# Layer 1 attention: scores as 64-row products of head pairs, and P.V with one mask and a difference of values

**Profiler page.** How to read it: one execution, slowest core, us unless ns; L and a number is a source line. 1 busy time by engine, 2 the same in 40 slices (tenths; PEclk the granted TensorE clock), 3 DMA queues, 4 the chain that set the end, 5 groups by cost and what they waited for, 6 DMA issues and landing times.

```text
span 1539.0 us, 29713 instructions; the slowest of 8 cores (1524.0 to 1539.0 us)
## 1 busy us (share of the span) xinstructions
PE 1428.0 (93%) x8324; PEld 718.5 (47%) x8400; DVE 856.7 (56%) x1597; ACT 703.0 (46%) x1398; POOL 565.1 (37%) x943
## 2 busy tenths in 40 slices
PE   3999999999999999999999999879787999999884
PEld 2454444444444445646555444434434455455442
DVE  3355554653653653545555445247555777776774
ACT  4243442442443343424334323256554777677762
POOL 2421231231331331413223231144636566566454
PEclk9999999999999999999999999899998999999987
DMA  9994432441542432634242382368697676776532
GB/s 179 169 185 83 124 48 49 131 56 49 130 56 55 124 42 58 140 58 103 49 124 39 86 142 81 119 195 164 138 150 155 171 175 163 190 177 150 158 96 83
DMA packets 161576, 178.63 MB, mean 116 GB/s; under 512 B 115480, under 2 KB 125432, under 8 KB 157704
## 3 DMA queue, kind: packets, MB, share of 16 engines
q1 hardware_dynamic: 152776, 134.90, 33.7%
q0 software_dynamic: 8208, 41.42, 17.8%
q10 hardware_dynamic: 432, 0.41, 0.1%
HBM read 122.27 MB, written 67.78 MB: 123 GB/s over the span
## 4 chain that ended last, share of the span: by engine, by line
PE 75%; issue 6%; DVE 6%; DMA 5%; ACT 4%; POOL 3%; SPq 2%; DVEq 0%; ACTq 0%; POOLq 0%
PE ps L646 39%; PE ps L726 14%; PE ps L742 11%; PE ps L824 5%; PE ps L790 2%; DMA PF<-P 2%; ACT P L831 1%; DMA XP<-Kc 1%; PE ps L653 1%; ACT L831 1%; DVE SW L1069 1%; DMA qd<-qs 1%; PE ps L808 1%; PE ps L810 1%; SPq L613 1%
## 5 line engine op out<-in xcount | busy, mean ns | idle before, releaser
L646 PE MATMUL ps<-yT,we 128*128 128x512 bf16 (+1 forms) x3456 | 690.9, 362 | 0.0
L646 PEld LDWEIGHTS ps<-yT,we 128*128 128x128 bf16 x3456 | 337.2, 98 | 343.8 <-issue 2.8
L742 PE MATMUL ps<-yL,w 128*128 128x512 bf16 (+1 forms) x1096 | 253.4, 383 | 1.7 <-DVE y1s L971 1.5
L726 PE MATMUL ps<-wo,big 128*128 128x512 bf16 x1032 | 227.4, 379 | 6.4 <-DVE big L971 3.5
L831 ACT ACTIVATE P<-ps,nm 128x128 bf16<-128x128 f32 x512 | 144.6, 371 | 77.0 <-DVE nm L974 76.8
L971 DVE TENSOR_TENSOR h<-ps,h 128x512 f32<-128x512 f32 x130 | 89.2, 686 | 149.7 <-PE ps L726 136.6
L1304 POOL TENSOR_TENSOR big<-SW,SZ 128x512 bf16<-128x512 f32 (+1 forms) x72 | 94.8, 1317 | 208.5 <-DVE SW L971 208.5
L726 PEld LDWEIGHTS ps<-wo,big 128*128 128x128 bf16 x1056 | 103.0, 98 | 128.3 <-issue 7.4
L742 PEld LDWEIGHTS ps<-yL,w 128*128 128x128 bf16 x1096 | 104.4, 99 | 119.8 <-issue 9.6
L1069 DVE TENSOR_TENSOR_SCAN SW<-SU,wcar 128x512 f32<-128x512 f32 (+1 forms) x72 | 86.4, 1200 | 113.5 <-POOL SU L1287 94.4
L974 DVE SCALAR_TENSOR_TENSOR SZ<-SU,cstt,SZ 128x512 f32<-128x512 f32 (+1 forms) x144 | 101.8, 707 | 78.0 <-ACT SZ L831 66.1
(11 more groups left out here) (108 smaller groups left out, 1569.2 us busy)
## 6 DMA issues: line engine op xcount, KB each, us to landing
h<-x_ext SPq DMA_DIRECT2D x33, 512.0 KB, 5.5
h1d<-h SPq DMA_DIRECT2D x32, 512.0 KB, 2.9
h1d<-rowc POOLq DMA_DIRECT2D x32, 512.0 KB, 8.0
h<-h1d SPq DMA_DIRECT2D x32, 512.0 KB, 5.4
out<-h SPq DMA_DIRECT2D x32, 512.0 KB, 3.4
y1d<-y1s SPq DMA_DIRECT2D x33, 256.0 KB, 2.2
yL<-y1d SPq DMA_DIRECT2D x33, 256.0 KB, 5.3
we<-wB POOLq DMA_DIRECT2D x8, 1024.0 KB, 15.7
```

The lines of the kernel that those rows point to most:

```text
L646: r = e.matmul(out=ps[:, b, 0:n], lhsT=wk[:, kc, :], rhs=src(kc), start=kc == 0, stop=kc == 7)
L726: r = e.matmul(out=ps[:, bk, :], lhsT=big[:, kc, 128 * st:128 * st + 128], rhs=wo[:, kc, 512 * nh:512 * nh + 512], start=o == 0, stop=o == 15)
L742: r = e.matmul(out=ps[:, b, 0:n], lhsT=wk[:, kc, :], rhs=src(kc), start=kc == 0, stop=kc == 7)
```

**Starting point.**

| what | value |
|---|---|
| time, median of 3 | 1545.3 us (1539.01 to 1545.6) |
| profiled execution: its own time, span of its slowest core | 1540.57 us, 1539.0 us |
| spans of the 8 cores | 1524.0 to 1539.0 us |
| granted TensorE clock, by core | 0.977 to 0.983 |
| TensorE busy, matmul / weight load | 1428.0 us (93%) / 718.5 us |
| VectorE busy | 856.7 us (56%) |
| ScalarE busy | 703.0 us (46%) |
| GpSimd busy | 565.1 us (37%) |
| chain that ended last, by engine | PE 75%, issue 6%, DVE 6%, DMA 5%, ACT 4%, POOL 3% |

**Task.**

```python
# layer 0: h = x + even_mixer(rms_norm(x))   (projections, causal pooling, short convolution, gate)
# layer 1: sliding-window attention, 16 query heads, 2 key/value heads, HEAD_DIM = 64, WINDOW = 128
q, k, v, z = split(y @ w_in + b_in)
q = partial_rotary(q); k = partial_rotary(k)          # the first 16 of 64 dimensions are rotated
kb, vb = previous block and own block of 128 keys     # 256 keys for 128 queries
scores = einsum("bnqkgd,bnskd->bnkgqs", qb, kb) * HEAD_DIM ** -0.5
diff = i + 128 - j                                    # i: query 0..127, j: key 0..255
scores = where((diff >= 0) & (diff < 128), scores, -inf)
m = maximum(max(scores), sink)
p = exp(scores - m)
denom = sum(p) + exp(sink - m)
out = einsum("bnkgqs,bnskd->bnqkgd", p / denom, vb)
h = h + (out * silu(z)) @ w_out + b_out
return rms_norm(h, final_norm_g)
```

**Change tried.**

- Scores: each step issues four matmuls in place of two. Each has a 64-row stationary operand and a 64-row moving operand of 256 columns (rows 0 to 63 for key/value group 0, rows 64 to 127 for group 1); the groups alternate and write different PSUM banks. `Kt` holds each key once; `Kbd`, its zeroed halves and the second ScalarE copy are gone. The rows of `q` and `k` are reordered, so that a group's 64 dimensions stand in 64 neighbouring partitions.
- Rotation of the keys: `Kc`, `XP` and `tk` are used over 128 partitions in place of 32, with factors 1 and 0 where nothing is rotated; the swapped halves come by four DMAs in place of two.
- P.V: with PU + PL = PF, it computes PF times own values plus PU times (previous minus own values). GpSimd makes `PU` alone; VectorE makes the difference `vdif` once for each tile of 512 tokens. TensorE still issues eight matmuls of 65 columns for each step. `PF` is now read by TensorE, so the transposing DMA of the next block waits for those matmuls of the block before.

```diff
@@ -375,13 +374,13 @@
     w1 = sbuf(a1, "w1", [128, 26, 1024], BF16)
     yL = sbuf(a1, "yL", [128, 2, 4, 8, 128], BF16)
     tq = sbuf(a1, "tq", [128, 2, 512], F32)
-    tk = sbuf(a1, "tk", [32, 2, 512], F32)
+    tk = sbuf(a1, "tk", [128, 2, 512], F32)
+    XP = sbuf(a1, "XP", [128, 512], F32)
+    vec = sbuf(a1, "vect", [128, NVEC], F32)
     rt = sbuf(a1, "rt", [128, 4, 512], F32)
     qs = sbuf(a1, "qs", [128, 8, 512], BF16)
     Kc = sbuf(a1, "Kc", [128, 512], F32)
-    vec = sbuf(a1, "vect", [128, NVEC], F32)
-    Kbd = sbuf(a1, "Kbd", [128, 2, 5, 2, 128], BF16)
-    XP = sbuf(a1, "XP", [32, 512], F32)
+    Kt = sbuf(a1, "Kt", [128, 2, 5, 128], BF16)
     vaug = sbuf(a1, "vaug", [128, 2, 5, 2, 65], BF16)
     nm = sbuf(a1, "nm", [128, 2, 16], F32)
     dm = sbuf(a1, "dm", [128, 2, 16], F32)
...
@@ -390,7 +389,7 @@
     P = sbuf(a1, "P", [128, 2, 2, 8, 128], BF16)
     PF = sbuf(a1, "PF", [128, 2, 8, 128], BF16)
     PU = sbuf(a1, "PU", [128, 2, 8, 128], BF16)
-    PL = sbuf(a1, "PL", [128, 2, 8, 128], BF16)
+    vdif = sbuf(a1, "vdif", [128, 2, 4, 2, 65], BF16)
     qT = sbuf(a1, "qT", [128, 2, 8, 512], BF16)
 
     attn = sbuf(a1, "attn", [128, 2, 1024], BF16)
...
@@ -488,19 +487,18 @@
             if i:
                 e.wait_ge(*sig["rt"].of((i - 1, 1)))
             for g, lo in enumerate((0, 16)):
-                src = table_rows(lo, 8, 128 + 512 * i, 512)
-                e.dma_start(out=tq[:, g, :], in_=custom_ap(src, [[0, 16], [TL, 8], [1, 512]])).then_inc(
-                    *sig["tq%d" % g].inc(i))
+                src = custom_ap(table_rows(lo, 8, 128 + 512 * i, 512), [[TL, 8], [0, 8], [1, 512]])
+                for kv in range(2):
+                    e.dma_start(out=tq[64 * kv:64 * kv + 64, g, :], in_=src).then_inc(*sig["tq%d" % g].inc((i, kv)))
 
         def tables_k(i):
             t0, n = (0, 128) if i < 0 else (128 + 512 * i, 512)
             if i >= 0:
                 e.wait_ge(*sig["kb"].of(i - 1))
-            src = custom_ap(table_rows(0, 8, t0, n), [[0, 4], [TL, 8], [1, n]])
-            e.dma_start(out=tk[:, 0, 0:n], in_=src).then_inc(*sig["tk0"].inc(i))
-            for x in range(2):
-                src = custom_ap(table_rows(8 + 8 * x, 8, t0, n), [[0, 2], [TL, 8], [1, n]])
-                e.dma_start(out=tk[16 * x:16 * x + 16, 1, 0:n], in_=src).then_inc(*sig["tk1"].inc((i, x)))
+            for g, rows, reps in ((0, table_rows(0, 8, t0, n), 2), (1, table_rows(8, 16, t0, n), 1)):
+                src = custom_ap(rows, [[0, reps], [TL, 16 // reps], [1, n]])
+                for kv in range(2):
+                    e.dma_start(out=tk[64 * kv:64 * kv + 16, g, 0:n], in_=src).then_inc(*sig["tk%d" % g].inc((i, kv)))
 
         for b in TILE_BLOCKS[0]:
             load_x(b)
...
@@ -579,9 +578,10 @@
                 n = 128 if i < 0 else 512
                 e.wait_ge(*sig["kcp"].of(i))
                 e.wait_ge(*(mm.of(("op", 0, 32, 1)) if i < 0 else sig["kr"].of(i - 1)))
-                for x in range(2):
-                    e.dma_start(out=XP[16 * x:16 * x + 16, 0:n], in_=Kc[16 - 16 * x:32 - 16 * x, 0:n]).then_inc(
-                        *sig["xk%d" % x].inc(i))
+                for x in range(4):
+                    lo = 64 * (x // 2)
+                    e.dma_start(out=XP[lo + 8 * (x % 2):lo + 8 * (x % 2) + 8, 0:n],
+                                in_=Kc[lo + 8 - 8 * (x % 2):lo + 16 - 8 * (x % 2), 0:n]).then_inc(*sig["xk%d" % x].inc(i))
                 if i == 0:
                     e.wait_ge(*mm.of(("vl", -1)))
                     load_yL(1)
...
@@ -609,7 +609,7 @@
                 e.wait_ge(*sig["pexp"].of((i, 2 * j + 1)))
                 if i >= 1:
                     e.wait_ge(*sig["pu"].of((i - 1, j)))
-                    e.wait_ge(*sig["pl"].of((i - 1, j)))
+                    e.wait_ge(*mm.of(("pv", i - 1, 2 * j + 1)))
                 e.dma_start(out=PF[:, j, :, :], in_=P[:, i % 2, j, :, :].rearrange("p h t -> p (h t)"),
                             transpose=True).then_inc(*sig["pT%d" % j].inc(i))
             if what == "st":
...
@@ -787,27 +787,29 @@
                 pr = (4 * i + j) % 2
                 b = claim([2 * pr, 2 * pr + 1], ("sc", i, j), ("pexp", (i, j)))
                 for c2 in range(2):
-                    r = e.matmul(out=ps[:, b + c2, :], lhsT=qT[:, t % 2, 2 * j + c2, 128 * st:128 * st + 128],
-                                 rhs=Kbd[:, t % 2, st:st + 2, :, :].rearrange("p a b t -> p (a b t)"), start=True, stop=True)
+                    for kv in range(2):
+                        half = slice(64 * kv, 64 * kv + 64)
+                        r = e.matmul(out=ps[:, b + kv, 256 * c2:256 * c2 + 256],
+                                     lhsT=qT[half, t % 2, 2 * j + c2, 128 * st:128 * st + 128],
+                                     rhs=Kt[half, t % 2, st:st + 2, :].rearrange("p a t -> p (a t)"), start=True, stop=True)
                 r.then_inc(*mm.inc(("sc", i, j)))
             if what == "sv" and values_of(i, j):
                 i, j = values_of(i, j)
                 t, st = divmod(i, 4)
                 u = j // 2
                 if j % 2 == 0:
+                    e.wait_ge(*sig["pT%d" % (j // 2)].of(i))
                     e.wait_ge(*sig["pu"].of((i, j // 2)))
-                    e.wait_ge(*sig["pl"].of((i, j // 2)))
                 if st == 0 and j == 0:
-                    e.wait_ge(*sig["vd"].of(t))
-                    e.wait_ge(*(sig["kcy"].of((t - 1, 1)) if t else sig["vd"].of(-1)))
+                    e.wait_ge(*sig["vdf"].of(t))
                 b = claim(proj_bank(), ("pv", i, j), ("nrm", (i, j)))
                 for c2 in range(2):
                     for kv in range(2):
-                        hh = 4 * (j % 2) + 2 * c2 + kv
-                        o = 128 * (2 * c2 + kv)
-                        e.matmul(out=ps[:, b, o:o + 65], lhsT=PU[:, u, hh, :], rhs=vaug[:, t % 2, st, kv, :], start=True,
-                                 stop=False)
-                        r = e.matmul(out=ps[:, b, o:o + 65], lhsT=PL[:, u, hh, :], rhs=vaug[:, t % 2, st + 1, kv, :],
+                        hh = 4 * (j % 2) + 2 * kv + c2
+                        o = 128 * (2 * kv + c2)
+                        e.matmul(out=ps[:, b, o:o + 65], lhsT=PF[:, u, hh, :], rhs=vaug[:, t % 2, st + 1, kv, :],
+                                 start=True, stop=False)
+                        r = e.matmul(out=ps[:, b, o:o + 65], lhsT=PU[:, u, hh, :], rhs=vdif[:, t % 2, st, kv, :],
                                      start=False, stop=True)
                 r.then_inc(*mm.inc(("pv", i, j)))
             if what == "fa":
...
@@ -920,10 +922,8 @@
                 if i >= 2:
                     e.wait_ge(*mm.of(("sc", 4 * (i - 2) + 3, 3)))
                     e.wait_ge(*sig["kcy"].of((i - 2, 0)))
-                for kv in range(2):
-                    dst = Kbd[:, 0, 0:1, kv, :] if i < 0 else Kbd[:, i % 2, 1:5, kv, :]
-                    act(dst, Kc[:, 0:128 * nb].rearrange("p (b t) -> p b t", b=nb), AF.Copy, scale=col(C_KV + kv)).then_inc(
-                        *sig["kad"].inc(i if kv else (i, "half")))
+                dst = Kt[:, 0, 0:1, :] if i < 0 else Kt[:, i % 2, 1:5, :]
+                e.copy(out=dst, in_=Kc[:, 0:128 * nb].rearrange("p (b t) -> p b t", b=nb)).then_inc(*sig["kad"].inc(i))
             if what == "qc":
                 e.wait_ge(*mm.of(("ql", i, j)))
                 if i >= 1:
...
@@ -943,11 +943,11 @@
                 if i >= 2 and j % 2 == 0:
                     e.wait_ge(*sig["pT%d" % (j // 2)].of(i - 2))
                 b = bank_of[("sc", i, j)]
-                for c2 in range(2):
-                    for kv in range(2):
-                        hh = 4 * (j % 2) + 2 * c2 + kv
-                        r = act(P[:, i % 2, j // 2, hh, :], ps[:, b + c2, 128 * kv:128 * kv + 128], AF.Exp, scale=0.125,
-                                bias=nm[:, i % 2, 4 * j + 2 * c2 + kv:4 * j + 2 * c2 + kv + 1])
+                for kv in range(2):
+                    for c2 in range(2):
+                        hh = 4 * (j % 2) + 2 * kv + c2
+                        r = act(P[:, i % 2, j // 2, hh, :], ps[:, b + kv, 256 * c2:256 * c2 + 128], AF.Exp, scale=0.125,
+                                bias=nm[:, i % 2, 4 * j + 2 * kv + c2:4 * j + 2 * kv + c2 + 1])
                 r.then_inc(*sig["pexp"].inc((i, j)))
             if what == "es":
                 e.wait_ge(*sig["dm"].of(i))
...
@@ -1143,13 +1143,21 @@
                    vec[:, V_BV:V_BV + 128].rearrange("p (k d) -> p k d", k=2).unsqueeze(1).to_broadcast([128, nb, 2, 64]),
                    ALU.add).then_inc(*sig["vd"].inc(i))
             if what == "sv":
-
+                if j == 1 and i % 4 == 2 and i // 4 + 1 < NT1 or (i, j) == (0, 3):
+
+                    t = 0 if i == 0 else i // 4 + 1
+                    e.wait_ge(*(sig["kcy"].of((t - 1, 1)) if t else sig["vd"].of(0)))
+                    e.wait_ge(*sig["vd"].of(t))
+                    if t >= 2:
```

(54 more changed lines are left out.)

**Effect.** Slower: a run takes 4.7% more time than it did.

The changed kernel takes 1619.57 us (median) against 1545.3 us: the ratio is 1.0467, with a 95% interval of 1.044 to 1.0493. It is slower by 4.7%, outside the range of the prediction. The medians in this document are over all runs of a kernel, those included in which some cores ran at a lower clock, while the ratios compare only the runs without that, so what an edit is worth is given by ratios: 4.67% of 1545.3 us is 72 us.

The account below looks back on a forecast made before the run. The prediction took TensorE to bound the stretch, busy for 97.40 of 100 us in mid layer 1. Gains of 6 us from the score steps and 6 us from the mask, 12 us plus a small remainder, gave 1531 us, range 1511 to 1556.

Parts of the forecast that it names:

- the emptying of the array: Slower case at the score steps: full emptying at both changes, 44 us against 28 and 6, about 1555 us; slower, chance 0.25.
- The array's form: Score steps on TensorE: side-by-side groups gain 28 us, two form changes a step cost 22 us, leaving 6 us gained.
- The second mask: Mask work leaving GpSimd, 71.5 us: only TensorE's 11.7 us of waiting for it counts, of which 6 us is gained.
- The later release of `PF`: Transposing DMAs: they can be delayed, but the products needing them come nearly a block later; no cost was put on it.

**Why the prediction was wrong.**

The prediction was 1531 us in a range of 1511 to 1556; measured were 1619.6 us, 4.7% more than before. It weighed TensorE's and GpSimd's work, and named the emptying of the array as the way to a slower kernel. The step that failed is one that was never costed: the new order of the rows of `q` and `k` was taken as free, at 0 us, although it changes the shape of every write of `q`. That shape cost about 66 us.

**The main cause is the write of `q` to memory.** The groups' dimensions now lie in 64 neighbouring partitions, so a write of 128 KB goes to two separate runs of 64 rows, and its slowest dimension is 2 where it was 8. This line of the change is not among those of the diff above:

```diff
-                    dst = custom_ap(q_d[i % 2, 16 * p], [[512, 8], [4096, 16], [1, 512]])
+                    dst = custom_ap(q_d[i % 2, 8 * p], [[64 * 4096, 2], [512, 64], [1, 512]])
```

Such writes move 48 GB/s at a DMA share of 0.14, the work of about two of 16 engines; four of them take 9.56 us to issue where they took 2.66, and the last one of the first tile lands after 8.96 us in place of 4.13. SP's queue works in order, so transposes, loads and the read of `qT` behind them come late. TensorE's wait for `qT` rises from 1.8 to 28.0 us, and that for the gates `zg` of ScalarE from 12.2 to 32.8 us. GpSimd's wait for transposed `P` rises from 101.8 to 209.8 us, but part of this is only the time in which it made the second mask before: in kernels that keep both masks this wait is 168.3 us with whole writes and 83.0 us with each write issued as two DMAs. With each write of the changed kernel issued as two DMAs of 64 rows (half writes, from here on) and nothing else changed, the kernel took 1550.98 us, and its ratio to the kernel before fell from 1.0467 to 1.0039: about 66 of the 72 us came back. TensorE's wait for `qT` fell to 7.2 us and that for `zg` to 13.9 us. That the engines used are two is read from the share and the rate; no run shows them one by one. The Trainium skill, page "DMA: Bandwidth & Descriptors", section "Rules for kernel authors", says that the number of engines is set by the slowest dimension (of a size other than 1) of the access patterns, and that an outermost dimension below 16 confines the DMA to at most that many engines; by that rule, the share of 0.14 here and the 0.48 with 64 rows outermost agree.

**Lateness costs twice.** TensorE's idle time grows, and its granted clock falls with it, from 1.00 to 0.95 between 1250 and 1350 us. TensorE was busy for 1451.5 us in the changed kernel and for 1432.0 us with half writes, with the same 8656 matmuls. A line of the timeline after, beside one of before:

```profile
1296.39 3.50 PE L776 MATMUL ps<-w,yL 128*128 128x128 bf16 x32 [5.49 <-ACT zg L833]
```

```profile
1306.30 1.95 PE L776 MATMUL ps<-w,yL 128*128 128x128 bf16 x32
```

The same 32 matmuls take 3.50 us after an idle time of 5.49 us, with a granted clock of 0.52 from 1296.4 to 1299.8 us (the level of 1.2 GHz for nearly all of it), and 1.95 us without idle time, at a clock of 1.00 (2.4 GHz). So of the 68.0 us between the spans of the profiled executions (1617.8 us with whole writes, 1549.8 us with half writes), 19.5 are longer matmuls and 48.5 are idle time. Beside the kernel before, the spans are 78.8 us apart and the busy times 23.5 us (1428.0 us before), but 76 of its 8400 matmuls are missing from its trace, so that 23.5 is at most the matmuls' part.

**The array's form: mis-sized, and small.** The prediction took the two groups of rows to run side by side in full, a gain of 28 us, and the two changes of the array's form in each step to cost 22 us, half of what full emptying would: 6 us in favour. The traces show 0.10 us more ahead of a score step and 0.11 us behind it (0.33 us in place of the 0.22 of full overlap), together 0.21 us a step, 27 us over 128 steps. A step with the eight matmuls ahead of it takes 2.15 us, against 2.16: about 1 us in all. The overlap is real (the two matmuls of a pair start 3 or 4 ns apart), and what is lost on entering and leaving the four takes it back. The Trainium skill, page "TensorEngine Tiling (Array Packing)", section "Key Properties", says that changing the tiling mode drains TensorE; the extra 0.10 and 0.11 us agree with that, though no run here takes the drain by itself.

**The second mask, put at 6 us: right in direction, too small.** Two kernels with half writes, one with one mask and two buffers of `PF`, the other with both masks, took 1546.81 and 1561.2 us (ratios to the kernel before 1.0000 and 1.0085, whose intervals do not touch): about 13 us. The prediction counted only TensorE's direct waits for the mask. What else rests on GpSimd was not taken apart.

**The later release of `PF`, put at nothing: a miss, of half a per cent.** The prediction reasoned that the products that need the transposes come nearly a block later. With that wait alone added to the kernel before, it took 1553.76 us, 1.0061 [1.0037, 1.0085], and with a second buffer of `PF` the changed kernel went from a ratio of 1.0467 to 1.0413. The 98.0 us that SP's queue waited there looked like the whole loss in the trace of the changed kernel, and were not. In the change as made, the one mask and the single, later released `PF` come together, and their sum is close to the 6 us that the prediction had for both: with half writes the ratio is 1.0039 against 1.0085 with both masks (about 7 us, the intervals overlap a little), with whole writes 1.0467 against 1.0504 (about 6 us). That is luck: one step was too small by about 7 us and the other left out about as much.

**What stays open.** With both masks and half writes the kernel is 0.85% slower than before the change (1.0085 [1.0054, 1.0116]) although TensorE's steps take the same time. In its trace the read of `qT` is issued at 1012.7 us, where it was 1004.7, and from 985 to 1050 us TensorE is busy for 50.26 us in place of 53.88. The same loss at the start of layer 1 shows in the kernel with one mask, two buffers of `PF` and half writes (49.83 us), which is as fast as before the change, so there something else pays for it. The finer loads of tables and keys, the 64 more issues and the wider rotation are candidates; no run parts them.

**What to carry to other kernels.**

When a change reorders partitions or rows, write down the outermost dimension of every DMA that touches them, on both sides, before and after: here 8 became 2 in 64 writes of 128 KB and cost about 66 us, though the bytes stayed the same. A stretch in which an issue takes microseconds while the DMA share stands near one or two tenths was the sign; splitting each transfer so that a long dimension is outermost was the cure. And the queue's longest wait in the stretch that slowed down (98 us here) need not be the cause: adding that wait alone to the kernel before cost 0.6%.

**What the runs showed of the hardware.**

Writes of 128 KB whose slowest dimension was 2 (2 runs of 64 rows) moved 48 GB/s at a DMA share of 0.14, and issues behind and among them took up to 10.8 us; the same bytes as two DMAs of 64 rows each moved 142 GB/s at 0.48, together with what else was under way, and no transposing DMA took more than 4.3 us to issue.

Four matmuls with 64-row operands of 256 columns, alternating between the upper and the lower 64 rows, hold TensorE for 0.33 us among full-height matmuls, where two full ones of 512 columns hold it for 0.44 us. Entering such a group added 0.10 us, and leaving it about 0.11 us, so that a group of four with 256 columns each pays for its own entry and exit and no more.
